# A hybrid recurrence and convolution block: x tiles queued ahead of the weights, block 1's normalisation placed between block 0's exponentials, convolution sums in the transposes' PSUM bank, and a reordered last block

**Profile.** The page is one execution under the profiler, slowest core; times in us unless marked ns, Lnnn a source line. Parts: engine busy times, 40 slices in busy tenths (PEclk is TensorE's granted clock), DMA queues, the critical chain, the costliest instruction groups (busy, mean ns, idle before and its releaser), DMA issues.

```text
span 385.6 us, 6534 instructions; the slowest of 8 cores (384.0 to 385.6 us)
## 1 busy us (share of the span) xinstructions
PE 325.1 (84%) x1884; PEld 163.9 (43%) x1884; DVE 239.1 (62%) x406; ACT 223.8 (58%) x414; POOL 40.0 (10%) x99
## 2 busy tenths in 40 slices
PE   0299361999999799999998999999998999669992
PEld 0178131454444355454443454544443445234440
DVE  3425642058996567389984674689745558466654
ACT  3529703379767644788866455787546343667421
POOL 0650201000110001000201011000000021000011
PEclk9999886599999999999999999999999999899998
DMA  7999999993023232520040523000103145200114
GB/s 129 231 173 217 208 171 173 210 183 60 3 82 82 71 96 109 164 55 3 33 130 0 139 82 132 35 1 3 54 0 111 57 163 142 77 2 2 56 54 163
DMA packets 10114, 37.20 MB, mean 96 GB/s; under 512 B 1248, under 2 KB 1376, under 8 KB 9312
## 3 DMA queue, kind: packets, MB, share of 16 engines
q1 hardware_dynamic: 6624, 24.12, 20.6%
q0 software_dynamic: 3312, 12.65, 18.9%
q10 hardware_dynamic: 144, 0.02, 0.0%
HBM read 38.94 MB, written 8.39 MB: 123 GB/s over the span
## 4 chain that ended last, share of the span: by engine, by line
PE 69%; ACT 14%; issue 7%; DVE 4%; DMA 3%; POOL 1%; ACTq 1%; SPq 0%; POOLq 0%; DVEq 0%
PE ps L293 38%; PE ps L398 14%; PE ps L318 5%; DMA on<-x 3%; ACT Rbf L605 2%; PE ps L272 2%; DVE xn L806 2%; PE ps L308 2%; ACT sa L528 1%; ACT sx L644 1%; PE tr L256 1%; ACT em L591 1%; ACT sa L537 1%; PE sx L387 1%; PE tr L330 1%
## 5 line engine op out<-in xcount | busy, mean ns | idle before, releaser
L293 PE MATMUL ps<-hT,wg 128*128 128x512 bf16 x640 | 147.3, 381 | 5.7 <-ACT sa L659 5.6
L293 PEld LDWEIGHTS ps<-hT,wg 128*128 128x128 bf16 x640 | 61.5, 98 | 76.4 <-issue 9.5
L398 PE MATMUL ps<-wout,mixT 128*128 128x512 bf16 x256 | 57.2, 379 | 0.6 <-DVE mixT L941 0.6
L293 PE MATMUL ps<-hT,wp 128*128 128x512 bf16 x224 | 57.1, 407 | 0.1
L398 PEld LDWEIGHTS ps<-wout,mixT 128*128 128x128 bf16 x256 | 24.7, 98 | 29.4 <-issue 2.2
L293 PEld LDWEIGHTS ps<-hT,wp 128*128 128x128 bf16 x224 | 22.5, 104 | 27.8 <-issue 8.5
L659 ACT ACTIVATE sa<-ps 128x512 f32<-128x512 f32 x32 | 18.7, 597 | 15.7 <-PE ps L293 11.8
L806 DVE SCALAR_TENSOR_TENSOR xn<-xa,rstd,gbc 128x1024 bf16<-128x1024 f32 x12 | 15.4, 1280 | 14.8 <-POOL rstd L1123 6.6
L560 ACT COPY ktok<-tr 128x512 bf16<-128x512 bf16 x16 | 9.3, 583 | 25.2 <-PE tr L330 24.9
L855 DVE CAST_PREDICATED scm<-cb_sb,sx 128x512 bf16<-128x512 uint16 x16 | 10.9, 686 | 19.9 <-PE sx L341 19.9
L318 PE MATMUL ps<-wp,hT 128*128 128x512 bf16 x96 | 22.7, 379 | 0.0
(11 more groups left out here) (123 smaller groups left out, 494.6 us busy)
## 6 DMA issues: line engine op xcount, KB each, us to landing
xa<-x SPq DMA_DIRECT2D x10, 512.0 KB, 5.7
on<-x SPq DMA_DIRECT2D x10, 512.0 KB, 5.1
wg<-w_g POOLq DMA_DIRECT2D x5, 1024.0 KB, 43.5
bb<-x SPq DMA_DIRECT2D x8, 512.0 KB, 4.2
out<-on SPq DMA_DIRECT2D x8, 512.0 KB, 2.7
out<-bb SPq DMA_DIRECT2D x8, 512.0 KB, 2.7
wp<-w_p POOLq DMA_DIRECT2D x12, 256.0 KB, 11.9
wout<-w_out POOLq DMA_DIRECT2D x1, 2048.0 KB, 69.2
```

The source lines that it names most:

```text
L293: ins = pe.matmul(bank[:], w, hT[j % 2][:, k, :], start=(k == 0), stop=(k == 7))
L398: ins = pe.matmul(bank[:], mixT[:, k, i * 128:(i + 1) * 128], wout[:, k, hf * 512:(hf + 1) * 512], start=(n == 0), stop=(n == 7))
```

**Starting point.**

| what | us |
|---|---|
| median of 3 runs (386.41 to 439.28) | 388.53 |
| profiled execution, slowest core | 387.42 |
| span of that core in the trace | 385.6 |
| PE busy | 325.1 (84%) |
| DVE busy | 239.1 (62%) |
| ACT busy | 223.8 (58%) |
| POOL busy | 40.0 (10%) |

**Reference program.**

```python
h = rmsnorm(x, norm_gain)                       # (2048, 1024) a sequence
q, f_logit, i_in, z_a, u, gate_b, gate_c, z_b = split(h @ w_in)
f = lb + (1 - lb) * sigmoid(f_logit);  k = 1 - f
S_t = diag(f_t) S_{t-1} + k_t v_t^T;   o_t = S_t^T q_t      # 4 heads of 128
o_a = grouped_rmsnorm(o, hgrn_gain, 4 groups) * silu(z_a)
y_b = gate_b * causal_conv3(gate_c * u)
o_b = grouped_rmsnorm(y_b, conv_gain, 8 groups) * silu(z_b)
out = rmsnorm(x + concat(o_a, o_b) @ w_out, final_gain)
```

**Modification.** What it does, in five parts.

1. *Start.* x1 to x3 leave SP's queue and stand on POOL's queue between `cb` and the weights, and POOL no longer waits for x1. The two gains are laid out 128 rows deep by the host, so their DMAs read 512 KB each instead of one row 128 times.
2. *Block 1's tiles.* `square_x(4)` to `(7)` on ACT stand between the exponentials of block 0 and ahead of all copies of k; `normalise(4)` to `(7)` on DVE move ahead of work on k and q; `transposes(6)` goes ahead of `k_tokens(0, 0)`, and `transposes(7)` ahead of the other three.
3. *Convolution sums.* `sum_c` takes the bank `tr` instead of one of `sx`. In the middle blocks `sum_c(j, 3)` stands one projection earlier on PE; on DVE `gate_y(j, 3)` stands ahead of `conv_norm(j, 2)` and `head_norm(j, 3)`, `head_norm(j, 0)` ahead of `scan(j + 1, 3)`, `k_inverse(j + 1, 3)` behind `gate_y(j, 1)`; on ACT `square_out(4 * j - 1)` stands behind the second `copy_k`.
4. *Last block.* New lists on PE, ACT and DVE. A small Ln behind the copies of k makes the table load happen there; another one behind the Silus does so for the tail.
5. *Tail.* The last block's output squares are taken in halves, their reciprocal root by three small ACT instructions instead of two on POOL, and the very last tile is scaled and stored in halves.

The diff, cut to its core:

```diff
@@ start: SP and POOL
             load_x(0)
-            sp.dma_start(out=gbc[:], in_=ng_d.partition_broadcast(128)).then_inc(d_gbc, 16)
-            for t in range(1, 4):
-                load_x(t)
+            sp.dma_start(out=gbc[:], in_=ng_d).then_inc(d_gbc, 16)
             sp.wait_ge(d_w[GU], 16)
...
             pool.dma_start(out=cb[:], in_=cb_d).then_inc(d_cb, 16)
-            pool.wait_ge(d_xa[1], 16)
...
+            for t in range(1, 4):
+                load_x(t)
             for i in range(8):
                 load_wp(i)
@@ sum_c (PE) and rstd_c (ACT)
-                bank, prev = sx.put(("sc2", j, c))
+                bank, prev = tr.put(("sc2", j, c))
...
-                pe.matmul(bank[:], avg64, csq[:], start=True, stop=True).then_inc(sx.full, 1)
+                pe.matmul(bank[:].bitcast(F32), avg64, csq[:], start=True, stop=True).then_inc(tr.full, 1)
@@ PE, after q3 of block 0
+            transposes(6)
             k_tokens(0, 0)
-            transposes(6)
-            k_tokens(0, 1)
             transposes(7)
-            k_tokens(0, 2)
-            k_tokens(0, 3)
+            for i in range(1, 4):
+                k_tokens(0, i)
@@ PE, end of a middle block
                 inproj(j, GZA, 1)
+                sum_c(j, 3)
                 inproj(j, GZA, 2)
-                sum_c(j, 3)
                 inproj(j, GZA, 3)
@@ ACT, middle block
                     if j:
                         copy_k(j, i)
+                    if j and i == 1:
+                        square_out(4 * j - 1)
                     tanh_f(j + 1, i)
-                    if j and i == 0:
-                        square_out(4 * j - 1)
@@ DVE, middle block
                 gate_u(j, 0)
+                head_norm(j, 0)
                 scan(j + 1, 3)
                 k_inverse(j + 1, 1)
-                head_norm(j, 0)
...
                 taps(j, 1)
-                k_inverse(j + 1, 3)
                 head_norm(j, 1)
                 gate_y(j, 1)
+                k_inverse(j + 1, 3)
...
                 gate_y(j, 2)
-                head_norm(j, 3)
                 gate_u(j, 3)
                 taps(j, 3)
+                gate_y(j, 3)
                 conv_norm(j, 2)
-                gate_y(j, 3)
+                head_norm(j, 3)
                 conv_norm(j, 3)
@@ ACT, last block
             copy_k(j, 3)
+            act.activation(out=pd[:, 22:23], in_=epsb[:], func=AF.Ln).then_inc(a_tab, 1)
...
             for k in z_order(j):
                 silu(j, k)
+            act.activation(out=pd[:, 23:24], in_=epsb[:], func=AF.Ln).then_inc(a_tab, 1)
             for i in range(4):
-                square_out(4 * j + i)
+                for hf in range(2):
+                    square_last(i, hf)
+                rstd_last(i)
@@ new on ACT
+            def rstd_last(i):
+                act.wait_ge(a_ssq2, 4 * (NB - 1) + 2 * i + 2)
+                act.activation(out=ss3[:, 2 * i:2 * i + 1], in_=ss3[:, 2 * i:2 * i + 1], func=AF.Identity,
+                               scale=1.0 / D, bias=epsb[:, 0:1]).then_inc(a_r2, 1)
+                act.wait_ge(a_r2, 3 * i + 1)
+                act.activation(out=ss3[:, 2 * i + 1:2 * i + 2], in_=ss3[:, 2 * i + 1:2 * i + 2], func=AF.Ln,
+                               scale=1.0 / D, bias=ss3[:, 2 * i:2 * i + 1]).then_inc(a_r2, 1)
+                act.wait_ge(a_r2, 3 * i + 2)
+                act.activation(out=rstd2[:, NT - 4 + i:NT - 3 + i], in_=ss3[:, 2 * i + 1:2 * i + 2], func=AF.Exp,
+                               scale=-0.5).then_inc(a_r2, 1)
@@ DVE, last block: final(t) waits for a_r2 and, for the last tile, works in halves
+                for half in ((slice(0, D),) if t < NT - 1 else (slice(0, 512), slice(512, D))):
+                    dve.scalar_tensor_tensor(out=xout[t % 4][:, half], in0=xout[t % 4][:, half],
+                                             scalar=rstd2[:, t:t + 1], in1=fgbc[:, half],
+                                             op0=ALU.mult, op1=ALU.mult).then_inc(v_fin, 1)
```

More of the change, by code:

```diff
@@ L131, in build_nc @@
         d_xa = [sem(f"d_xa{i}") for i in range(NXA)]
-        d_xp = [sem(f"d_xp{i}") for i in range(6)]
+        d_xp = [sem(f"d_xp{i}") for i in range(7)]
         d_xo = [sem(f"d_xo{i}") for i in range(4)]
@@ L164, in x_ready @@
         def x_ready(t):
[L166 to L168 removed]
+            if 1 <= t <= 7:
+                return d_xp[t - 1], 16
+            return d_xa[t % 2], 16 * (1 if t == 0 else t // 2 - 2 - t % 2)
         def x_tile(t):
@@ L538, in square_out, with square_last @@
                                accum_out=ss2[:, t:t + 1]).then_inc(a_ssq2, 1)
+            def square_last(i, hf):
+                t = 4 * (NB - 1) + i
+                half = slice(hf * 512, (hf + 1) * 512)
+                act.wait_ge(v_add, 2 * t + hf + 1)
+                if i == 0 and hf == 0:
+                    act.wait_ge(v_mix, 8 * NB)
+                act.wait_ge(a_ssq2, t + i + hf)
+                act.activation(out=junk[:, half], in_=xout[i][:, half], func=AF.Square,
+                               accum_out=ss3[:, 2 * i + hf:2 * i + hf + 1]).then_inc(a_ssq2, 1)
+            def rstd_last(i):
[8 more added lines that the diff above has]
+                               scale=-0.5).then_inc(a_r2, 1)
             def rstd_x(t):
@@ L641, in rstd_c @@
                 n = 4 * j + c
-                bank, full = sx.get(("sc2", j, c))
-                act.wait_ge(sx.full, full)
-                act.activation(out=bank[:], in_=bank[:], func=AF.Ln, bias=epsb[:, 0:1]).then_inc(a_cln, 1)
+                bank, full = tr.get(("sc2", j, c))
+                sums = bank[:].bitcast(F32)
+                act.wait_ge(tr.full, full)
+                act.activation(out=sums, in_=sums, func=AF.Ln, bias=epsb[:, 0:1]).then_inc(a_cln, 1)
                 act.wait_ge(a_cln, n + 1)
@@ L647, in rstd_c @@
                     act.wait_ge(v_cn, n)
-                act.activation(out=rsc[:], in_=bank[:], func=AF.Exp, scale=-0.5).then_inc(a_crs, 1)
+                act.activation(out=rsc[:], in_=sums, func=AF.Exp, scale=-0.5).then_inc(a_crs, 1)
             def silu(j, k):
@@ L678, in act_program @@
                 tanh_f(0, h)
-            log_f(0, 0)
-            log_f(0, 1)
-            log_f(0, 2)
-            log_f(0, 3)
+            for h in range(4):
+                log_f(0, h)
+            copy_v(0, 0)
+            copy_v(0, 1)
             exps(0, 0)
-            for i in range(4):
-                copy_v(0, i)
+            copy_v(0, 2)
+            copy_v(0, 3)
+            square_x(4)
             exps(0, 1)
+            square_x(5)
             exps(0, 2)
-            square_x(4)
+            copy_hT(4)
             exps(0, 3)
-            square_x(5)
-            copy_hT(4)
-            copy_k(0, 0)
             square_x(6)
-            copy_k(0, 1)
             square_x(7)
             copy_hT(6)
-            copy_k(0, 2)
-            copy_k(0, 3)
+            for i in range(4):
+                copy_k(0, i)
             for j in range(NB - 1):
@@ L998, in dve_program @@
             scan(0, 1)
+            scan(0, 2)
             k_inverse(0, 0)
-            scan(0, 2)
+            scan(0, 3)
+            normalise(4)
             k_inverse(0, 1)
-            scan(0, 3)
+            normalise(5)
             k_inverse(0, 2)
             q_decayed(0, 0)
-            normalise(4)
+            copy_hT(5)
             k_inverse(0, 3)
             q_decayed(0, 1)
-            normalise(5)
             q_decayed(0, 2)
-            copy_hT(5)
+            normalise(6)
             q_decayed(0, 3)
-            normalise(6)
             normalise(7)
@@ L1093, in dve_program @@
             conv_norm(j, 0)
+            gate_y(j, 2)
             update(j, 2)
-            gate_y(j, 2)
             head_norm(j, 1)
@@ L1098, in dve_program @@
             conv_norm(j, 1)
-            update(j, 3)
             taps(j, 3)
             gate_y(j, 3)
+            update(j, 3)
             head_norm(j, 2)
@@ L1174, in pool_program @@
                         rstd_x(4 * j + 8 + i)
-                for i in range(3):
+                for i in range(3 if j + 1 < NB else 0):
                     rstd_out(4 * j + i)
-            rstd_out(NT - 1)
         with nc.Block() as block:
@@ L1219 @@
     cb = _consts()
-    ng = np.ascontiguousarray(np.asarray(norm_gain, np.float32).reshape(1, D))
-    fg = np.ascontiguousarray(np.asarray(final_norm_gain, np.float32).reshape(1, D))
+    ng = np.tile(np.asarray(norm_gain, np.float32).reshape(1, D), (128, 1))
+    fg = np.tile(np.asarray(final_norm_gain, np.float32).reshape(1, D), (128, 1))
     if "nc" not in _NC_CACHE:
```

68 lines of the change are left out of this document (35 added, 33 removed).

**Predicted.** TensorE was taken to bound the blocks, with most of the possible gain ahead of 69.9 us. Savings of 1.1 + 10.7 + 6.0 + 3.9 + 0.8 = 22.5 from 387.42 gave 365 us, range 357 to 374.

**After the run.** New time over old: 0.9339, so faster.

The changed kernel takes 362.08 us (median of 4 runs, 361.65 at the fastest) against 388.12 for the kernel before beside it: a ratio of 0.9339, with a 95% interval of 0.9297 to 0.9382. The profiled execution took 362.05 us, with a span of 360.5 on core 6, the slowest; the eight spans lie between 355.1 and 360.5. The sum in the prediction had come out at 364.9. One of the four executions took 415.47, with the cores of one die at a granted clock of 0.82; the ratios leave such executions out.

What follows compares the result with a forecast made beforehand.

Steps and rivals of the forecast that it cites:

- Start: Up to the first projection: full gain and x1 to x3 on POOL's queue bring it earlier by 1.1 us (0 to 4.6).
- Hand-over: From first projection to block 1's first forget projection: squares between the exponentials let the latter start earlier, 10.7 us saved here.
- the low level of the clock for q1 to q3: Hand-over: TensorE assumed at 1.2 of 2.4 GHz for these projections; staying high would save 2.3 us more.
- high clock: Rival at the hand-over: clock high from 42 us on, 2.3 us more there, some 2.7 in following projections; 360; chance 0.10.
- Middle blocks: Three middle blocks: shorter waits on the Silu and at the copy of k, less a small loss; 6.0 us saved.
- the 5.4 for the Silu: Middle-block ends: earlier gate_y(3) and convolution sum let TensorE resume 1.8 us sooner, three times.
- the 0.3 for `head_norm(j,0)`: Middle blocks: its move makes VectorE stand about 0.6 us and gate_y(j,0) hold a q projection's bank; net loss 0.1 a block.
- Last block: Last block: waits at convolution sums go, a new one ahead of GZB3 comes; 3.9 us saved (2 to 5.1).
- 2.9 will too: Last block: the 2.9 us wait ahead of GZB3 will lower the clock for one group, costing 1.2 us.
- Early x tiles: Rival at the start: only the slow gain held POOL's queue, so x tiles come earlier; 361.4 us; chance 0.14.
- the convolution's wait: Rival in the middle blocks: the late convolution keeps its wait as sum and load slide with conv_norm; 370; chance 0.12.
- the slow clock of the last block: Slower rival: clock falls at the last block's 1.2 us wait and stays low to the end; 393; chance 0.02.

Runs made afterwards that it cites:

- h1: Changed kernel with block 1's tiles back in the old order on ScalarE, VectorE and TensorE; 376.0 us, ratio 0.9699.
- m2: Changed kernel with a middle block's last convolution sum again behind the third GZA projection and gate_y(j,3) behind conv_norm(j,2); 366.5 us, ratio 0.9451.
- m1: Changed kernel with head_norm(j,0) of the middle blocks again behind k_inverse(j+1,1); 359.2 us, ratio 0.9262.
- l1: Changed kernel with last-block gates in other banks: GZB2 in the outputs' bank, GZA0 and GZA1 in the sx banks; 357.1 us, ratio 0.9209.
- t1: Changed kernel with the old tail: whole squares, reciprocal root on POOL, last tile scaled and stored whole; 363.2 us.

**Why the prediction came out as it did.**

The forecast was 365 in a range of 357 to 374; 362.1 came. Between the spans of the slowest cores 25.1 us went (385.6 to 360.5) where 22.5 were summed, and the terms did not all behave.

*Start, 1.1 predicted (0 to 4.6).* On core 6 1.96 came against core 7 before, between the two ends. But the step that carries it, that the full gain and the place on POOL's queue bring x1 sooner, is hardly borne out: with both taken back, all but some 0.5 of it was still there in the median. That the number lies in its range is luck. The Trainium skill (DMA: Bandwidth & Descriptors, section "Anatomy of one DMA — SWDGE (gpsimd) path") has about 2 us as the fixed part of such a DMA; `cb`, ahead of everything on that queue, took 7.8 to land even in the changed kernel, so the trace still does not agree.

*Hand-over, 10.7 predicted.* The mechanism is shown by h1, and the size was too small: between the slowest cores it is (69.73 - 21.73) - (55.78 - 19.77) = 12.0, in the medians 12.3, and h1 puts 1.4 more into block 0. (The prediction counted from 69.9, the end of its window; the first forget projection had started at 69.73.) The step that failed is the low level of the clock for q1 to q3: only q1 ran at it. The rival "high clock" had this, though not its reason; TensorE idled 4.32 ahead of transposes 4, as that rival said, and the clock did fall there, but for one projection. Its 2.7 in the projections behind came in part: 1.4, since six of the eight cores have block 1's first forget projections at the high level.

*Middle blocks, 6.0 predicted.* 7.0 came (2.6, 2.5 and 1.9), but 1.2 to 1.4 of block 0's 2.6 are the clock behind the hand-over, named above. Following TensorE from matmul to matmul through the three blocks, before and after, gives the whole sum. Gained: 5.1 ahead of the first Silu, 3.4 at the outputs' bank, 1.2 at the copies of k (0.9 predicted), 0.6 at the second convolution sum, 1.2 in block 0's first forget projections. Lost: 4.5 ahead of the q projection that needs `gate_y(j,0)`. (The rows of waits can show some tenths less, as a wait counts only from the modelled end of a matmul.) So the 5.4 for the Silu were nearly right, and m2 gives 5.1 too. The step that failed is the 0.3 for `head_norm(j,0)`: m1 prices it at 1.9. The prediction named the stand of 0.6 and the bank it would hold, and then let the outputs' bank wait pay for it; but the bank of the q projection had nothing to spare, as even m1, with the instruction back in its place, waits 0.7 for it in two of the three blocks. Such waits, "new waits of a microsecond in the middle blocks", were among the prediction's own signs of being wrong. What covered the loss stood in no term either: of the two waits a block at the outputs' bank one stays away in m1 too (2.4 in six before, 1.4 in three), some 1.5 by TensorE's order; `k_inverse(j+1,3)`, now behind `head_norm(j,1)`, would explain it, but that was not tried.

*Last block, 3.9 predicted.* 3.5 on core 6 against core 7 before, 4.2 in the medians. Both waits were where the prediction put them: 0.93 at a head's sum of squares (1.2 predicted), 2.91 ahead of GZB3 (2.9 predicted), and l1 shows that this bank was the whole cause. The step from the two older waits to "2.9 will too" held on five of the eight cores: 45.6 us without the fall of the clock, 46.9 to 47.3 with it. The load of the function table that the prediction priced at 1.28 shows as 1.28, with ScalarE's next instruction 0.02 behind it:

```profile
299.43 1.28 ACT L790 ACT_TABLE_LOAD   x1
300.73 0.20 ACT L790 ACTIVATE pd_sb<-epsb 128x1 f32<-128x1 f32 x1
```

The drain of 1.38 that the Trainium skill (ScalarE: Activation LUTs, section "What ACT_TABLE_LOAD costs") adds does not show here.

*Tail, 0.8 predicted.* 0.6, by the stretch of t1.

*The rivals.* Early x tiles did not come, the convolution's wait did not stay, the hand-over was not halved, and the slow clock of the last block lasted for one group, not to the end. The total is close in part by luck: the gains that were sized too low or stood in no term (at the start, 1.3 to 1.6 at the hand-over, 1.2 to 1.4 behind it, 1.5 at the outputs' bank) outweighed the 1.9 of the new wait.
